# Layer norm of output tiles 12 to 14 in a gated two-mixer encoder layer: other sums, another order

### Which function is being tuned?

```python
# per batch element: x (2048, 1024) float32
h = x @ w_in                       # q, k, v, gate paths of mixers A and B, merge gates
ya = (windowed_sink_attention(qa, ka, va, sink) * silu(za)) @ w_proj_a
yb = (blockwise_global_attention(rope(rms(qb)), rope(rms(kb)), vb) * silu(zb)) @ w_proj_b
y = (sigmoid(ga + b_a) * ya + sigmoid(gb + b_b) * yb) @ w_out
r = DN_ALPHA * x + y               # DeepNorm residual
mu = mean(r); var = mean((r - mu) ** 2)
out = (r - mu) * rsqrt(var + LN_EPS) * ln_g + ln_b
```

### Which lines change?

For tiles 12 to 14 the merge on VectorE also gives each half's row sum (`accum_out`), and `bn_stats` and `bn_aggr` go. VectorE adds the two sums and makes minus the mean; ScalarE squares the centred tile and sums the squares, with the squares themselves thrown away into a free part of G. Three ticks later (`spread`) VectorE makes the variance, GpSimd the power of -0.5 and the scaled mean, and ScalarE normalizes the whole tile. The gain of tiles 12 and 13 is on GpSimd as before; tile 14, which had two fused passes on VectorE (`gain`, `back`), now has the ScalarE pass and a gain pass and a bias pass on VectorE. The bias pass and store of tile 12 come 7 ticks after its `spread`; that of tile 13 comes while tile 15's power is made; gain, bias and store of tile 14 come behind tile 15's last pass. Tile 15 keeps its own statistics.

```diff
+                    if 12 <= t < 15:
+                        s.op("dve", lambda e: e.scalar_tensor_tensor(
+                            out=xh, in0=xh, scalar=4.0 * DN_ALPHA, in1=PS[:, bank, :], op0=ALU.mult, op1=ALU.add,
+                            accum_out=SUMS[:, st, h:h + 1]),
+                            reads=pk(bank) + [("XB", i, h), rg], writes=[("XB", i, h), ("SUMS", st, h)])
+                        if h == 1:
+                            centred()
+                        return
                     stt(xh, xh, 4.0 * DN_ALPHA, PS[:, bank, :], ALU.mult, ALU.add,
                         pk(bank) + [("XB", i, h), rg], [("XB", i, h)])
...
+            def centred():
+                tt("dve", SUMS[:, st, 2:3], SUMS[:, st, 0:1], SUMS[:, st, 1:2], ALU.add,
+                   [("SUMS", st, 0), ("SUMS", st, 1)], [("SUMS", st, 2)])
+                s.op("dve", lambda e: e.tensor_scalar(out=SM[:, st, 3:4], in0=SUMS[:, st, 2:3], scalar1=-1.0 / DM,
+                                                      scalar2=None, op0=ALU.mult),
+                     reads=[("SUMS", st, 2)], writes=[("SM", st, 3)])
+                s.op("act", lambda e: e.activation(out=JUNK, in_=xb[:, :], func=AF.Square, bias=SM[:, st, 3:4],
+                                                   accum_out=SUMS[:, st, 3:4]),
+                     reads=xb_keys(i) + [("SM", st, 3), rg], writes=[("G", 0), ("G", 1), ("SUMS", st, 3)])
+                later(3, spread)
+
+            def spread():
+                s.op("dve", lambda e: e.tensor_scalar(out=SM[:, st, 0:1], in0=SUMS[:, st, 3:4], scalar1=1.0 / DM,
+                                                      scalar2=16.0 * LN_EPS, op0=ALU.mult, op1=ALU.add),
+                     reads=[("SUMS", st, 3)], writes=[("SM", st, 0)])
+                tt("pool", SM[:, st, 1:2], SM[:, st, 0:1], NHALF[:], ALU.pow, [("SM", st, 0), ("NHALF",)], [("SM", st, 1)])
+                tt("pool", SM[:, st, 2:3], SM[:, st, 1:2], SM[:, st, 3:4], ALU.mult, [("SM", st, 1), ("SM", st, 3)],
+                   [("SM", st, 2)])
+                scale(0, 2)
+                if t < 14:
+                    affine("pool", LNG, ("LNG",), ALU.mult, 0, 2)
+                    if t == 12:
+                        later(7, shift)
+                    else:
+                        ends.append(shift)
+                else:
+                    ends.append(lambda: affine("dve", LNG, ("LNG",), ALU.mult, 0, 2))
+                    ends.append(shift)
...
-                if t in (12, 13, 15):
+                if t == 15:
+                    ends.pop(0)()
                     s.op("dve", lambda e: e.tensor_scalar(out=SM[:, st, 2:3], in0=MV[:, st, 0:1], scalar1=SM[:, st, 1:2],
...
             def norm():
-                if t in (12, 13):
-                    scale(0, 2)
-                    affine("pool", LNG, ("LNG",), ALU.mult, 0, 2)
-                    later(4, shift)
-                elif t < 15:
+                if t < 12:
                     gain(0, 2)
                     jobs.append(store)
                 else:
...
                     send(1, 2)
+                    while ends:
+                        ends.pop(0)()
```

More of the change, by code:

```diff
@@ L222, in build_program @@
         SM = sb("SM", [128, 2, 4], F32)
+        SUMS = sb("SUMS", [128, 2, 4], F32)
         NHALF = sb("NHALF", [128, 1], F32)
@@ L534, in build_program @@
         jobs = []
+        ends = []
         quiet = [False]
@@ L744, in build_program @@
         XBK, YBK = 4, 5
+        JUNK = G[:, 0:2, :].rearrange("p a f -> p (a f)")
         st_n = [0]
```

### What did one profiled run look like?

The page is one execution under the profiler, slowest core; times in us unless marked ns, Lnnn a source line. Parts: engine busy times, 40 slices in busy tenths (PEclk is TensorE's granted clock), DMA queues, the critical chain, the costliest instruction groups (busy, mean ns, idle before and its releaser), DMA issues.

```text
span 656.5 us, 15062 instructions; the slowest of 8 cores (651.8 to 656.5 us)
## 1 busy us (share of the span) xinstructions
PE 599.5 (91%) x5128; PEld 237.8 (36%) x5128; DVE 374.1 (57%) x740; ACT 390.4 (59%) x515; POOL 127.2 (19%) x193
## 2 busy tenths in 40 slices
PE   2789988998899999999999999999999999999990
PEld 0356643333233333333333333333333333344440
DVE  3088861334647353546775755366668445498467
ACT  0055678887586677665757576766786687721220
POOL 2267634011001111110131111011211110113022
PEclk9789999999899999999999999999999999999996
DMA  8986907935105444422455624345673423436303
GB/s 120 140 139 111 140 2 148 172 44 122 33 1 98 65 65 65 66 28 39 97 109 117 130 51 90 55 65 101 110 210 66 110 28 58 66 129 134 59 1 129
DMA packets 26779, 57.71 MB, mean 88 GB/s; under 512 B 3024, under 2 KB 5200, under 8 KB 26448
## 3 DMA queue, kind: packets, MB, share of 16 engines
q0 software_dynamic: 21520, 39.36, 39.5%
q1 hardware_dynamic: 5184, 17.38, 7.6%
HBM read 86.65 MB, written 8.39 MB: 145 GB/s over the span
## 4 chain that ended last, share of the span: by engine, by line
PE 77%; DVE 9%; issue 5%; ACT 4%; DMA 3%; POOL 1%; DVEq 0%; ACTq 0%; POOLq 0%
PE PS L257 76%; DMA SZ<-ws 3%; ACT PT L266 3%; DVE G L272 1%; DVE O L269 1%; ACT G L266 1%; DVE T L269 1%; DVE D L835 1%; PE PS L405 1%; DVE QB L272 1%; DVE STT L579 1%; DVE WR L269 0%; DVE SZ L272 0%; DVE QA L272 0%; DVE R L840 0%
## 5 line engine op out<-in xcount | busy, mean ns | idle before, releaser
L266 ACT ACTIVATE PT<-PS 128x1024 bf16<-128x1024 f32 (+1 forms) x304 | 293.7, 1018 | 105.2 <-PE PS L257 103.2
L257 PE MATMUL PS<-XT,WROT 128*128 128x512 bf16 x896 | 220.3, 382 | 4.0 <-DVE G L272 3.7
L257 PEld LDWEIGHTS PS<-XT,WROT 128*128 128x128 bf16 x896 | 77.4, 98 | 118.2 <-issue 44.4
L276 POOL DMA_DIRECT2D WROT<-wg x100 | 53.4, 536 | 289.6 <-PE PS L257 288.7
L257 PE MATMUL PS<-PT,VX 128*32 128x512 bf16 (+3 forms) x1376 | 98.0, 359 | 10.4 <-DVE O L269 7.7
L257 PE MATMUL PS<-QB,KB 64*128 64x512 bf16 x512 | 80.9, 383 | 5.9 <-ACT PT L266 5.1
L272 DVE SCALAR_TENSOR_TENSOR G<-G,PS 128x512 f32<-128x512 f32 x64 | 43.0, 683 | 71.5 <-PE PS L257 64.6
L266 ACT ACTIVATE G<-PS,CVH 128x512 f32<-128x512 f32 x64 | 44.1, 688 | 62.5 <-PE PS L257 62.5
L257 PE MATMUL PS<-SZ,XT 128*128 128x384 bf16 (+1 forms) x256 | 59.7, 380 | 16.3 <-DMA XT<-xT 15.5
L257 PE MATMUL PS<-SZ,WR 128*128 128x512 bf16 x256 | 63.9, 380 | 1.9 <-ACT G L266 1.5
L257 PE MATMUL PS<-WR,T 128*128 128x512 bf16 x256 | 60.7, 380 | 0.4 <-DVE T L269 0.2
(11 more groups left out here) (68 smaller groups left out, 440.4 us busy)
## 6 DMA issues: line engine op xcount, KB each, us to landing
WROT<-wg POOLq DMA_DIRECT2D x100, 256.0 KB, 6.8
T<-x SPq DMA_DIRECT2D x8, 512.0 KB, 6.2
out<-T SPq DMA_DIRECT2D x8, 512.0 KB, 2.9
QB<-x SPq DMA_DIRECT2D x6, 512.0 KB, 6.1
out<-QB SPq DMA_DIRECT2D x6, 512.0 KB, 3.0
SZ<-ws POOLq DMA_DIRECT2D x8, 256.0 KB, 9.6
XT<-xT POOLq DMA_DIRECT2D x2, 1024.0 KB, 9.4
WR<-wo POOLq DMA_DIRECT2D x8, 256.0 KB, 18.5
```

The lines of the kernel that those rows point to most:

```text
L257: s.op("pe", lambda e: e.matmul(out, lhsT=lhsT, rhs=rhs, start=start, stop=stop, skip_group_check=skip), reads=reads, writes=writes)
L266: s.op("act", lambda e: e.activation(out=out, in_=in_, func=func, **kw), reads=reads, writes=writes)
L276: s.op(eng, lambda e: e.dma_start(out=out, in_=in_), reads=reads, writes=writes, dma=True)
```

### How fast was the old version?

| what | value |
|---|---|
| time, median of 3 runs | 658.12 us (656.56 to 658.15) |
| the profiled execution's own time | 658.44 us |
| span of its slowest core (core 7) | 656.5 us |
| spans of the 8 cores | 651.8 to 656.5 us |
| TensorE matmul busy | 599.5 us (91%) |
| VectorE, ScalarE, GpSimd busy | 374.1, 390.4, 127.2 us |
| TensorE in the chain that ended last | 77% of the span |
| last matmul ends | 641.1 us |
| VectorE busy, 628.6 to 641.1 us | 8.95 us, 18 instructions |
| GpSimd's power of -0.5 on 128x1, tiles 13 and 15 | 0.55 us |
| merge of tile 15's second half begins (VectorE) | 648.15 us |

### What happened to the run time?

Run time stayed within half a per cent, down by 0.16%.

Timed on one chip with the kernel before, 18 runs each, the changed kernel takes 656.21 us (median) against 657.31. The ratio is 0.9984, with a 95% interval of 0.9976 to 0.9992: 0.16% or about 1.1 us faster, clear of noise and small.

A forecast was written before the change was run, and what follows sets the result against it. VectorE's backlog was taken to set the end: some 4.3 us less work, partly lost to waits; last pass near 652.6 plus a 3.0 us store gives 655.6 against 656.5. Predicted 657.1 us, range 655.5 to 658.6.

The forecast's parts named there:

- The chain: Tail, tiles 12 to 14: squares 12 end near 633.5 us, gain 12 near 638.9, scaling 13 near 641.5, squares 14 near 642.8.
- the second merge of tile 15: VectorE's merge of tile 15's second half: to start near 643.2 us instead of 648.15.
- The last pass: VectorE's last pass in the tail: to come near 652.6 us against 654.1 before.
- the end: End of the kernel's profile: 655.6 us against 656.5, 0.9 to 1 us gained.
- The last store: Store behind the last VectorE pass: a whole tile, not half, say 3.0 us instead of 2.4.
- VectorE's backlog sets the end: In the 13.1 us between last matmul and last VectorE pass, VectorE is busy 11.16 us, ScalarE 0.81.
- some 4.3 us less work: VectorE: six bn_stats removed, 4.1 us, and tile 14's two passes of 1.28 us become two of 1.23; not all comes back.
- the small steps: VectorE's small steps in the changed tiles: those added and removed were to about balance.
- The squares do hold up VectorE: Tiles 12 to 14: VectorE's variance step waits, in order, for ScalarE's squares, estimated at 1.25 us.
- GpSimd's product for tile 13: Step after tile 13's power, which waits for tile 12's gain pass; put at about 0.55 us.
- Tile 13's bias pass: VectorE, behind tile 15's second merge: an added pass of about 1.2 us, mostly beside the power.
- The risk that was named: Accumulating forms and GpSimd's small steps 0.3 to 0.5 us dearer each: tile 15 held another 3 us, kernel about 660.3 us.

### Why was the prediction right, and where its reason was not?

Places in the tail are counted from the start of the last 57 matmuls, those of the output tiles (628.63 us in the profile before).

**The main cause: the order of the work and the division of the small steps, not the smaller amount of work.** Before, VectorE made the step behind GpSimd's power of -0.5 itself, and stood still for the power in tiles 12, 13 and 15, 2.7 us in all. With the new order and the new division of the small steps, but the old statistics on VectorE, the kernel took 655.08 us against 656.76 (ratio 0.9974, 0.9961 to 0.9987). VectorE was as busy in the tail as before (19.96 against 20.11 us), waited 0.5 us for GpSimd, and its last pass came 2.30 us earlier. Of the 2.15 us less waiting, 1.86 are the waits of tiles 12 and 13, which went because GpSimd now makes the scaled mean behind its power. That run had the small steps on GpSimd, ScalarE's pass for tile 14 and the new places of the bias passes together; how much each brings in time was not measured. The new places do count: with the new statistics and small steps but the bias passes and tile 14's passes as before, the kernel took 658.63 us, 0.33% slower than the kernel before (interval 0.20 to 0.46%), though VectorE had 3.9 us less to do, because it stood 4.3 us for GpSimd's gain passes.

**The new statistics cost a little.** On top of the new order they bring the last pass 0.40 us later (23.19 to 23.59) and make the tail 0.35 us longer (26.24 to 26.59 us). The traces show that difference; the intervals of the two times overlap.

**Point by point.** The forecast was 657.1 us, 1.0 us gained on the 658.12 then known; 656.21 and 1.1 gained on 657.31 were measured. The chain was laid out to bring the second merge of tile 15 at 643.2 us, 14.6 into the tail; it came at 14.24. The last pass was put at 652.6 us, 24.0 into the tail, and came at 23.59; the end was put at 655.6, 27.0 into the tail, and came at 26.59. The last store, a whole tile, was given 0.6 us more; it took 0.62. That VectorE's backlog sets the end was right for the time behind the last matmul: each time its last pass moved, the end moved with it, but for the store.

**The step that failed** is the account of the gain: "some 4.3 us less work", of which some is lost because VectorE stands still for ScalarE's squares. The work did go, 3.91 us of it (the small steps did not balance but added 0.35 us). But the run with the old work and the new order gains more, so on balance that work earned nothing. The forecast named no wait for TensorE. In the same order, 3.04 of 3.76 us of the work taken away stood ahead of the last matmul's end, where there is no backlog once it is gone: VectorE waits 2.7 us more there for TensorE's matmuls. Its waits for the squares, 2.0 us in all, take more than what is left. Nor did the forecast have the wait for GpSimd's power as a term of its own, though it stood in the trace before; it came into the sum only through the times of the chain. The sum was right because it followed the instructions one by one; its explanation was not.

**The squares do hold up VectorE**, as said. With them left out (the variance a constant) the kernel took 654.46 us, and the last pass came 1.23 us earlier, at 22.36 us. VectorE's direct waits for them are 0.24, 0.56 and 1.23 us. Against the run with the old statistics (23.19 us), row sums with squares that cost nothing would gain 0.83 us; the real squares take 1.23 back.

**One term was mis-sized, and one was right by luck.** GpSimd's product for tile 13 was estimated at 0.55 us; it takes 0.19 alone, and took 0.99 because VectorE's bias pass of tile 12 ran at that time. The chain still held, since tile 12's gain pass was through 0.3 us sooner than laid out. Tile 13's bias pass was to run mostly beside tile 15's power; the forecast's times leave 0.9 us for it (652.6 less 643.2, 6.0 and 2.5). It did cost 0.88: the way from VectorE's last step before the power to its first step behind grew from 0.96 to 1.84 us. But the reason was another, that the power took 1.44 us instead of 0.55. An estimate from the same trace, with VectorE going on at the end of the 1.23 us pass, is a cost of some 0.4 us without that. The trace before showed the same 1.44 us for tile 14's power beside a bias pass, and the forecast used only the 0.55 of the others.

**The risk that was named**, accumulating forms and GpSimd's small steps 0.3 to 0.5 us dearer, came in part. The accumulating forms were not dear: their extra records take 0.08 us on VectorE and 0.19 on ScalarE. The two small GpSimd steps beside bias passes were 0.80 and 0.89 us longer than alone, but tile 14's squares did not come later for it: they ended 14.0 us into the tail, laid out for 14.2.

### What carries over to other kernels?

In a tail that one engine's queue sets, list that engine's waits before its work: here 2.15 us less waiting paid in full, and 3.9 us less work paid nothing, most of it because it was taken away where the engine then waited for matmuls. Work handed to another engine comes back as a result, and the step that takes it in must stand late enough in the queue; a pass placed before its input was ready cost up to 2.3 us. When a change moves work and order together, run each without the other, and do not add the two up: the new order with the old work was 0.26% faster, the new work in the old places 0.33% slower, and both together 0.16% faster.

### What did the runs show of the hardware?

In these traces a step of GpSimd on one column that starts while VectorE adds or multiplies two tiles in SBUF ends only after that pass. Tile 15's power began 0.19 us into the bias pass and took 1.44 us; with the pass moved away and nothing else changed it took 0.55. The kernel before has the same 1.44 us, for tile 14's power begun 0.19 us into tile 13's bias pass. A long pass of GpSimd was held in the same manner: begun 0.16 us after the start of a VectorE bias pass of 1.23 us, its gain pass took 3.28 us against 2.35. The Trainium skill says so in "SBUF — State Buffer", section "SBUF: two separate sides": VectorE with two SBUF inputs and a GpSimd operation that reads SBUF take a shared pair of ports under an exclusive lock; whichever starts first has it for its whole instruction, and "the other fully blocks". The numbers here agree: what was added, 0.89 and 0.93 us, is nearly what was left of the VectorE pass (1.04 and 1.07 us). So a small GpSimd step that something waits for pays for such a pass beside it with 0.9 us here. That is a price and not a ban: with the bias pass moved to the end instead, the last VectorE pass came 0.25 us later (23.84 against 23.59), since the pass itself takes 1.2 us.
